# A rewritten merge stage, and the next head pair's operands asked for one transfer at a time

### What does this kernel compute?

```
h = rmsnorm(x);  proj = h @ w_in           # q, k, v, z of both branches, forget logits, two gates
FoX heads (8 of 64):   softmax(q k^T / 8 + cum_q - cum_k, causal) v
diff heads (4 of 2 maps x 64, values 128 wide):
    (softmax(map 0) - lambda softmax(map 1)) v, relative bias, chunk mask; then rmsnorm per head
yf = of * silu(fz);  yd = od * silu(dz)
merged = sigmoid(ga) * (yf @ w_up_fox) + sigmoid(gb) * (yd @ w_up_diff)
y = rmsnorm(x + merged @ w_o)
```

### What does the change do?

In `prompt_attention` an `L` event is now one map transfer, the side table goes ahead of the first one, and v has an event `S` of its own behind the last, with semaphores `v_in` that the first product of a pair waits for. The events of pair f + 1 stand ahead of the units 0 to 11 of pair f, one each.

```diff
-            return 16 * (7 if f % 2 else 3) * (f // 2 + 1)
+            return 16 * (6 if f % 2 else 2) * (f // 2 + 1)
...
-            out = [("L", 0, 0), ("L", 0, 1), ("L", 1, 0), ("L", 1, 1)]
+            out = []
+            for f in range(2):
+                for m in range(MAPS):
+                    out += [("L", f, m, n) for n in range(6)]
+                out.append(("S", f))
...
-                if u == b_first[b] and b % BLOCKS == 1 and 2 <= f + 1 < FT:
-                    out += [("L", f + 1, 0), ("L", f + 1, 1)]
+                at = u - b_first[f * BLOCKS]
+                if at < 12 and 2 <= f + 1 < FT:
+                    out.append(("L", f + 1, at // 6, at % 6))
+                    if at == 11:
+                        out.append(("S", f + 1))
...
+                    if (m, n) == (0, 0):
+                        if f >= 2:
+                            sp.wait_ge(b_scored, (f - 1) * 2 * NUF)
...
+                            if f == 0:
+                                sp.wait_ge(ones_set[0], 1)
+                            for i in range(MAPS):
+                                sp.dma_start(k2[f % 2][i][HD:HD + 2, :].bitcast(F32),
+                                             d["nck"][f + i]).then_inc(side_in[f % 2], 16)
...
-                                 [:, :, col * P:(col + 1) * P]).then_inc(side_in[f % 2], 16)
+                                 [:, :, col * P:(col + 1) * P]).then_inc(v_in[f % 2], 16)
...
+                if kt == 0 and b % BLOCKS == 0:
+                    pe.wait_ge(v_in[z], 16 * (b // BLOCKS // 2 + 1))
```

```diff
+        Y_KIND = [("d", 0), ("d", 1), ("f", 0), ("f", 1), ("d", 2), ("f", 2), ("d", 3), ("f", 3)]
...
+                for dt in range(DK):
+                    out.append(("U", c, dt))
...
+                    if c + 1 < CH and dt in (2, 4):
+                        out.append(("SQ", c + 1, dt // 2 - 1))
+                    if c + 1 < CH and dt in (4, 6):
+                        out.append(("MN", c + 1, dt // 2 - 2))
+                    out.append(("M", c, dt))
...
+                for n, (tt, h) in enumerate(slots):
+                    out.append(("O", c, tt, h))
+                    close()
+                    if c + 1 < CH:
+                        if n in (2, 3):
+                            out.append(("MN", c + 1, n))
+                        while j < min(8, [2, 4, 5, 6, 7, 8][n]):
+                            y_step(c + 1, j)
+                            j += 1
+                    out.append(("RA", c, tt, h))
+                    if h == 1:
+                        closing += [("RB", c, tt), ("RC", c, tt)]
...
+                    pool.wait_ge(out_made, r + 1)
+                    pool.dma_start(x_rows(*ev_[1:])[1], x[:, r % 2, :]).then_inc(x_out[r % 2], 16)
+                    if r + 2 < len(ROWS):
+                        pool.wait_ge(x_out[r % 2], 16 * (r // 2 + 1))
+                        pool.dma_start(x[:, r % 2, :], x_rows(*ROWS[r + 2])[0]).then_inc(x_in[r % 2], 16)
```

More of the change, by code:

```diff
@@ L953, in loads_y @@
-            def loads_y(c, n):
-                for j, ft in enumerate(Y_ORDER):
-                    if j >= 2:
[L956 to L962, removed]
+            sp.dma_start(gcol, d["subln_g"].rearrange("a p -> p a")).then_inc(const_in, 16)
@@ L976, in _ @@
-            load_weights(range(8))
-            loads_y(0, MERGE_N)
-            load_weights(range(8, 16))
-            with sp.Fori(0, LAST - 1) as c:
-                loads_g(c, MERGE_N)
-                loads_y(c + 1, MERGE_N)
-            loads_g(LAST - 1, MERGE_N)
-            loads_y(LAST, MERGE_LAST)
-            loads_g(LAST, MERGE_LAST)
+                        sp.wait_ge(y_made, c * 8 + 7 + dt)
+                    for side in range(2):
+                        sp.dma_start(pair[:, dt % 2, side, 0:width(c)], d["gT"][side * DK + dt, :, tokens(c)]).then_inc(pair_in[dt % 2], 16)
@@ L1190, in turn @@
-            def turn(c, n, n_next, tiles):
-                pe.wait_ge(y_lo_made, c * 8 + 8)
-                for dt in range(DK):
-                    pe.wait_ge(set_free[dt % 2], c * 5 + dt // 2 + 1)
+            for ev_ in EVENTS:
+                what = ev_[0]
+                if what == "MN":
+                    c, k = ev_[1:]
+                    g = c * N_DIFF + k
+                    pe.wait_ge(sq_made, g + 1)
+                    if g >= 2:
+                        pe.wait_ge(normed, g - 1)
+                    nc.tensor.matmul(mean[k % 2][:, 0:width(c)], ones[:], sq[:, k % 2, 0:width(c)], start=True, stop=True).then_inc(mean_made, 1)
+                elif what == "U":
+                    c, dt = ev_[1:]
+                    if c == 0 and dt % 4 == 0:
+                        pe.wait_ge(w_lo_made, 8 + 2 * dt)
+                    if dt >= 2:
+                        pe.wait_ge(mixed, c * 8 + dt - 1)
+                    elif c:
+                        pe.wait_ge(squared, 2 * row_at[c - 1, 1 + dt] + 2)
@@ L1201, in turn @@
-                            last = nc.tensor.matmul(out, lo, y_hi[:, ft, 0:n], start=False, stop=(k == 3))
+                            out = U[dt % 2][side][:, 0:width(c)]
+                            nc.tensor.matmul(out, hi, y_hi[:, ft, 0:width(c)], start=(k == 0), stop=False)
+                            nc.tensor.matmul(out, hi, y_lo[:, ft, 0:width(c)], start=False, stop=False)
+                            last = nc.tensor.matmul(out, lo, y_hi[:, ft, 0:width(c)], start=False, stop=(k == 3))
```

570 lines of the change are left out of this document (310 added, 260 removed).

### What does the profiler show before the change?

How to read it: one execution, slowest core, us unless ns; L and a number is a source line. 1 busy time by engine, 2 the same in 40 slices (tenths; PEclk the granted TensorE clock), 3 DMA queues, 4 the chain that set the end, 5 groups by cost and what they waited for, 6 DMA issues and landing times. The chain is left out here.

```text
span 3109.1 us, 38576 instructions
## 1 busy us (share of the span) xinstructions
PE 2787.4 (90%) x15257; PEld 2215.6 (71%) x15257; DVE 1258.5 (40%) x1875; ACT 1078.1 (35%) x2145; POOL 160.1 (5%) x115
## 2 busy tenths in 40 slices
PE   5999999999999999993798989989898992889987
PEld 4788888899899999992455655655565551777876
DVE  3343321144444322212334534543553445555554
ACT  3112233211011122221465656656565653222221
POOL 0122000012121000001000000000000000000000
PEclk9999999999999999995599989999998995999999
DMA  3454433368787766628104041340404005333332
GB/s 94 146 163 146 139 109 108 95 187 220 191 218 205 209 185 171 158 90 175 34 8 102 8 111 39 75 107 8 106 17 98 11 11 174 119 106 115 105 106 81
DMA packets 400274, 353.53 MB, mean 114 GB/s; under 512 B 42000, under 2 KB 365528, under 8 KB 393928
## 3 DMA queue, kind: packets, MB, share of 16 engines
q1 hardware_dynamic: 395040, 332.92, 39.7%
q0 software_dynamic: 5072, 18.35, 1.7%
HBM read 250.23 MB, written 100.71 MB: 113 GB/s over the span
## 5 line engine op out<-in xcount | busy, mean ns | idle before, releaser
L793 PE MATMUL p_acc<-p_h_hi,p_w_hi 128*128 128x384 f32 (+1 forms) x1960 | 719.7, 367 | 8.7 <-DVE p_h_lo L614 5.8
L795 PE MATMUL p_acc<-p_h_hi,p_w_lo 128*128 128x384 f32 (+1 forms) x1960 | 703.8, 359 | 0.0
L794 PE MATMUL p_acc<-p_h_lo,p_w_hi 128*128 128x384 f32 (+1 forms) x1960 | 703.4, 359 | 0.0
L1568 DVE TENSOR_REDUCE a_nmax<-a_sa 128x1 f32<-128x1024 f32 (+7 forms) x384 | 348.8, 912 | 581.7 <-PE a_sa L1650 580.7
L1543 ACT ACTIVATE a_e<-a_sb 128x512 f32<-128x512 f32 (+3 forms) x640 | 321.2, 532 | 324.5 <-PE a_sb L1676 320.5
L793 PEld LDWEIGHTS p_acc<-p_h_hi,p_w_hi 128*128 128x128 f32 x1960 | 370.5, 189 | 43.9 <-issue 8.8
L795 PEld LDWEIGHTS p_acc<-p_h_hi,p_w_lo 128*128 128x128 f32 x1960 | 370.3, 189 | 31.8
L794 PEld LDWEIGHTS p_acc<-p_h_lo,p_w_hi 128*128 128x128 f32 x1960 | 370.9, 189 | 29.4
L1514 ACT ACTIVATE a_sa<-a_sa,a_nmax 128x1024 f32<-128x1024 f32 (+7 forms) x384 | 323.2, 842 | 130.3 <-DVE a_nmax L1568 129.6
L1647 PE MATMUL a_sa<-a_k,a_q 128*128 128x512 f32 (+4 forms) x640 | 278.7, 436 | 99.4 <-ACT a_sa L1514 53.5
L1667 PE MATMUL a_sb<-a_q,a_k 128*128 128x512 f32 (+2 forms) x640 | 284.9, 445 | 49.3 <-DMA a_q<-a_c_lo 46.9
(11 more groups left out here) (215 smaller groups left out, 3341.1 us busy)
## 6 DMA issues: line engine op xcount, KB each, us to landing
p_raw<-in_w_in SPq DMA_DIRECT2D x98, 512.0 KB, 5.3
s_k_raw<-in_cache_fox_k SPq DMA_DIRECT2D x32, 512.0 KB, 7.9
s_v_raw<-in_cache_fox_v SPq DMA_DIRECT2D x32, 512.0 KB, 6.5
s_k_raw<-in_cache_diff_k SPq DMA_DIRECT2D x32, 512.0 KB, 7.4
s_v_raw<-in_cache_diff_v SPq DMA_DIRECT2D x32, 512.0 KB, 6.4
a_q<-scratch_q_hi SPq DMA_DIRECT2D x32, 512.0 KB, 12.3
a_k<-scratch_k_hi SPq DMA_DIRECT2D x32, 512.0 KB, 10.4
e_pair<-scratch_gT SPq DMA_DIRECT2D x80, 192.0 KB, 2.6
```

The costliest lines, as they stand in the source:

```text
L793: nc.tensor.matmul(acc[a % 2][:, 0:n], hi, h_hi[p][:, k, at:at + n], start=(k == 0), stop=False)
L794: nc.tensor.matmul(acc[a % 2][:, 0:n], hi, h_lo[p][:, k, at:at + n], start=False, stop=False)
L795: last = nc.tensor.matmul(acc[a % 2][:, 0:n], lo, h_hi[p][:, k, at:at + n], start=False, stop=(k == DK - 1))
L1568: nc.vector.tensor_reduce(nmax[:, b % 2, c, col:col + 1], scores_of(ev[1]), axes, ALU.max, negate=True).then_inc(a_maxed, 1)
```

### What were the times without the change?

| | us |
|---|---|
| three runs | 3103.4, 3104.34 (median), 3109.15 |
| the profiled execution: its own time | 3110.82 |
| its span, first to last instruction | 3109.1 |
| PE busy in the span | 2787.4 (90%) |
| DVE, ACT busy | 1258.5 (40%), 1078.1 (35%) |
| mean granted clock of TensorE | 0.941 of full speed |

### Did it help?

The kernel now needs 4.8% less time.

| | us |
|---|---|
| four runs after | 2953.75, 2954.34, 2955.54, 2960.66; median 2954.94 |
| before, four runs beside them | 3101.25 to 3109.15; median 3103.87 |
| ratio, 95% interval | 0.9522 [0.9504, 0.9539] |
| the profiled execution: its own time, its span | 2960.66, 2958.9 |
| mean granted clock | 0.962 (before 0.941) |

What follows compares the result with a forecast made beforehand. PE was taken as what the end waits for in both stages, held by queued c rows in attention and by gaps in merge. -50 + 7 - 27 - 73 + 5 = -138, from 3104.3 to 2966 us; range 2948 to 3006.

Steps and rivals of the forecast that it cites:

- Prefetch, -50: Attention, pairs 2 to 7: PE's six waits for the c rows and the lower clock behind them go, -50 us.
- Start, +7: Attention's start: forget sums go first and wait for DVE's memsets, delaying the queue, +7 us, between 0 and 9.
- Merge's start, -27: Merge before the first O: half weights and no reciprocals bring O's start to 2643, -27 us, between -15 and -29.
- U of chunk 0 over 35 us: Merge: listed among the signs in the profile after that would show the forecast wrong.
- The batching rule: Merge's start: batch to 1 MiB or more; 256 KB would give about 240 GB/s and make the step -21.
- Chunks, -73: Merge, first O to PE's end: four chunks of 68.9 us plus 56.4 and 21.8, 354 for 426.7, -73 us.
- the third mean, +5: Merge's chunks: the late third mean delays output and x, a wait of 0 to 2.5 us a chunk, +5 us.
- About 40 us of DVE's work in 68.9, since 2.55 per reciprocal leaves it: Merge's chunks: DVE has about 40 us of work in PE's 68.9, as the reciprocals of 2.55 leave it.
- (A): Rival, merge: DVE becomes the bound of O, 7 us more wait in each of five chunks, 3001; chance 0.16.
- (B): Rival, attention: the c rows wait as before, so -50 becomes 0, 3016 us; chance 0.12.
- (C): Rival, slower: maps of pair f + 1 come late for pass A, 3116 us with 25 us stands; chance 0.02.
- (D): Rival: the change doesn't do what it says, other equal gaps fill merge, nothing is left, 3104 us; chance 0.02.

Runs made afterwards that it cites:

- weights-first run: The changed kernel with eight of merge's twelve half weights split ahead of the first squares and means: 2953.92 us, ratio 0.9516.
- its own run: The changed kernel with O of each chunk waiting for all eight low parts of m before its first matmul, as before: 2982.78 us, ratio 0.9604.
- output-early run: The changed kernel with the last two steps of a token tile's output, scale and store, together in one half: 2956.61 us, ratio 0.9523.

### Why was the prediction right?

The forecast was 2966, the result 2954.94, inside 2948 to 3006. By its steps:

- **Prefetch, -50** (40.5 to 50.4). Right in its mechanism; the trace says -58.4. The three numbers of it: the six waits, 40.5 us, are gone; the blocks 1 of the pairs 1 to 6 take 168.9 us in place of 222.8, so 9.0 per prefetch, where I took 8.4 from the pairs 3 and 7 as the upper end; and 4.5 us elsewhere, within the 6 us that this stretch varies by. The mis-sized term is the work at the lower clock behind each stall, put at 1.65 us: 9.0 less the mean wait of 6.75 makes it 2.2. "The queue is nearly empty when the c rows come" was right, but not because "one 512 KB transfer is asked for a unit": map 1 comes in a run behind them.
- **Start, +7** (0 to 9). The trace says +3.3, and with the forget sums behind the first map again the stretch is 4.2 us shorter. The first map is asked for 7.0 us later in its stage (9.3 against 2.3 us behind SP's first issue), as reckoned. What failed is "everything behind shifts by 6.4": PE's first score comes 26.8 us into the stage and came at 27.3 before, when it waited for the forget sums that stood last; v, which stood ahead of map 1, is out of its way too. Only the end of the queue is later, and of the 7 us about half reach the c rows. Their wait was forecast near 12 us and is 9.65.
- **Merge's start, -27** (-15 to -29). -22.4. DVE was to be done with the splits 44.9 us behind the last copy; the last y low part is read by PE at 51.9, 7.0 later. The first squares came at 18.0 in place of 15.4. DVE then stood 8.5 us in place of 3: the 3.85 at the means of the tiles 2 and 3 had nearly been reckoned, but 1.51 and five times 0.63 of waiting for ACT's high parts had not; its own work was 15.2 in place of 16.4. From there on it went as reckoned, and the 2 us that I had kept for w_o weren't needed. My own sign of failure, "U of chunk 0 over 35 us", came true at 46.0 without meaning what I took it for: 15.6 us of it are the first tile, which starts as the y tiles come, waits 6.9 us between them and runs at a clock of 0.51; the other seven take 30.4 at 1.00. The weights-first run shows what the order costs: 6.5 us.
- **The batching rule** of the Trainium skill, "DMA: Bandwidth & Descriptors", section "Measured (HBM→SBUF, 128 partitions, SWDGE, issued from GpSimd)", against transfers of 256 KB: the strip above has 370 to 410 GB/s with twelve of them queued on SP, at the level of the earlier trace rows. Once they come, one lands every 0.66 to 0.69 us. The rate of about 240 that the rule led to isn't there. The squares' 2.6 us are the only part of the miss that comes with the transfers; the rest is order and waits of DVE.
- **Chunks, -73**, and **the third mean, +5**: -68 together, -69.4 measured. O's six halves take 34.06 us by the trace, 34.0 by the sum (32.7 and two means); O to O 69.3 to 69.7, 69 to 71 forecast. DVE's wait for x is there in five chunks, 25.0 us in all and at most 5.2 (4.7 reckoned), and reaches PE with 0.41 to 0.80 us a chunk, inside 0 to 2.5. PE's own time (68.9) and the tile-wise wait for the low parts are borne out, the latter by its own run. That PE has no wait left at the means, whose squares are a stage old, is what the trace shows; no run tests it alone. The output-early run shows that the cause was the place behind the third mean.
- **"About 40 us of DVE's work in 68.9, since 2.55 per reciprocal leaves it"**: the move of the reciprocal was costed at nothing in the chunks, because PE's own time was taken as the bound either way. For the forecast as it stands that did no harm. Put back, the reciprocals cost 9 us there, and 10.5 at the start, as the start's sum had it.
- **Rivals.** DVE as the bound of O (A) did not come: no chunk over 69.7 in this trace. The c rows did not wait (B). The maps were not late (C): pass A waits for a map only twice, at the start. Nothing was left out (D): both stages run alone give their share.

The traces differ by 12 us more than the 138 forecast: 8 from the prefetch, 4 from the start, 2 from the chunks and the end, 3 from the first stage's own variation, less 5 at merge's start. The medians give 11.

### What carries over to other kernels?

A small transfer that an engine will wait for shares its queue with everything asked for ahead of it, and the issue of a single store behind them held the queue's engine for 21 us; count the bytes that stand ahead of it when it is needed, and put the next stage's bulk behind it. Price a pause of PE by more than its length: where the clock went down with it, a pause of 2.99 us cost 4.6, and the wait taken piece by piece removed both. Where a median can't tell 4 us, the traces of a repeated kernel, cut at events on either side of the edit, still can, and the edits found so can be run together.

### What was not expected?

- The granted clock fell to the lower level behind a pause of 1.20 us in one execution and not in another, with the same attention code and the same pause; why is open. Single dips of this kind, 2 to 3 us each, make the same attention stretch take 953.9 to 960.3 us.
- Values first or last, 1 MB of them, made no difference to the c rows' wait (0.6 us in both), while the values behind all twelve maps, asked for at once, brought 49.0 us of waits, up to 10.4 each.
- Put back, the reciprocals hurt in the chunks, where DVE is busy for only 54% of the time without them (216.24 of 403.4 us): slack on average is not slack on a chain that must end at a given half.
